# First modulation loaded by feature and summed on TensorE alone, with the first latent job folded into the opening phase

## What was changed

The host lays the first two modulation blocks out by feature: `ada_first[j]` is one contiguous 1 MB piece with all 1,024 rows of the 128 shift and 128 scale features of slice j. TensorE sums a slice with 16 one-column matmuls and VectorE no longer takes part in that sum. As soon as a slice's gain and bias are known, the slice is transposed, modulated and split, and the four latent jobs of group 0 take it in, two slices behind, accumulating in four PSUM banks at once; all this now lies in `phase_begin`. The eight key and value pieces are loaded and split there too, their splitting woven in from slice 5 on (high on ACT, rest on DVE), so that `phase_keys` starts group 0 at the key jobs. The latent job is 288 columns wide in place of 320: the swapped copy of the rotary columns is gone, and the rotation reads the two halves crosswise. `g1`, `b1` and the biases are computed in another but equal order. `SLOTS` and `F_RING` stay 2 and 3.

```diff
-LATW = KV_RANK + 2 * ROPE
+LATW = KV_RANK + ROPE
 def phase_begin(nc, T, R, A):
+    AHEAD = 2
+    ADA_SLOTS = 5
+    WEIGHTS = 8
+    SLOTS = 2
+    EARLY = 4
+        ada = s.sb("ada", [P, ADA_SLOTS, ROWS, 2, P])
+        sums = [A["ps_col"], A["ps"][:, 4, :]]
+        def low_rest(eng, engine, i):
+            eng.wait_ge(w_high, i + 1)
+            engine.tensor_tensor(weight_target(i, "l"), weight_raw(i), weight_target(i, "h").bitcast(F32), ALU.subtract).then_inc(w_low, 1)
         @block.sync
...
-            for n in range(SLOTS):
-                m, k = n // 4, n % 4 * 2
-                rows = T["w_ada"].rearrange("(p k) n -> p k n", k=KD)[:, k:k + 2, m * D:(m + 1) * D]
-                sp.dma_start(raw[:, n, :, :], rows).then_inc(raw_loaded[n], 16)
             for m in range(2):
                 sp.dma_start(lat_raw[:, lat_rows(m), :], T["w_lat"].rearrange("(k p) n -> p k n", p=P)[:, lat_rows(m), :]).then_inc(lat_loaded[m], 16)
+            def load_weights(i):
+                if i >= SLOTS:
+                    sp.wait_ge(w_low, i - SLOTS + 1)
+                sp.dma_start(weight_raw(i), key_columns(T, i)).then_inc(raw_loaded[i % SLOTS], 16)
+            for j in range(KD):
+                if j >= ADA_SLOTS:
+                    sp.wait_ge(mod_summed, j - ADA_SLOTS + 1)
+                sp.dma_start(ada[:, j % ADA_SLOTS, :, :, :].rearrange("p r m f -> p (r m f)"), T["ada_first"][j]).then_inc(ada_loaded[j % ADA_SLOTS], 16)
+                if EARLY <= j < EARLY + SLOTS:
+                    load_weights(j - EARLY)
+            for i in range(SLOTS, WEIGHTS):
+                load_weights(i)
         @block.scalar
...
+            for k in range(KD):
+                act.wait_ge(turn_read, k + 1)
+                nc.scalar.activation(h_h[:, k, :], h_f[:, k % F_RING, :], ACT.Copy).then_inc(turn_high, 1)
+                if k > EARLY:
+                    weight_high(k - EARLY - 1)
+            for i in range(KD - EARLY - 1, WEIGHTS):
+                weight_high(i)
         @block.vector
...
-            for n in range(DIRECT, SLOTS):
...
-                        own.step(nc.vector.scalar_tensor_tensor(out=partial[:, m, :], in0=raw[:, n, b, :], scalar=c_act[:, k + b:k + b + 1], in1=partial[:, m, :], op0=ALU.mult, op1=ALU.add))
...
+            for k in range(KD):
+                modulation(k)
+                dve.wait_ge(turned, k + 1)
+                at_least(dve, turn_low, k - F_RING + 1)
+                nc.vector.tensor_scalar(h_f[:, k % F_RING, :], ps_t[:, k % 2, :, :].rearrange("p a b -> p (a b)"), R["g1"][:, k:k + 1], R["b1"][:, k:k + 1], ALU.mult, ALU.add).then_inc(turn_read, 1)
+                if k > EARLY:
+                    low_rest(dve, nc.vector, k - EARLY - 1)
+            for i in range(KD - EARLY - 1, WEIGHTS):
+                low_rest(dve, nc.vector, i)
         @block.tensor
...
+            def latents(k):
+                pe.wait_ge(turn_low, k + 1)
...
+                for t in range(4):
+                    rows = slice(t * P, (t + 1) * P)
+                    mm = products(pe, ps[:, t, 0:LATW], h_h[:, k, rows], h_l[:, k, rows], A["wl_h"][:, k, :], A["wl_l"][:, k, :], k == 0, k == KD - 1)
...
+            for j in range(KD):
+                pe.wait_ge(ada_loaded[j % ADA_SLOTS], 16 * (j // ADA_SLOTS + 1))
+                at_least(pe, mod_taken, j - 1)
+                for r in range(ROWS):
+                    for m in range(2):
+                        mm = add(j, m, ada[:, j % ADA_SLOTS, r, m, :], c_act[:, r:r + 1], r == ROWS - 1)
+                mm.then_inc(mod_summed, 1)
...
+                for t in range(4):
+                    mm = pe.transpose(ps_t[:, j % 2, t, :], x[:, t, j * P:(j + 1) * P], R["ident"][:, :])
+                mm.then_inc(turned, 1)
+                if j >= AHEAD:
+                    latents(j - AHEAD)
+            for k in range(KD - AHEAD, KD):
+                latents(k)
 def phase_keys(nc, T, W, R, A):
...
-            for n in range(SLOTS, 2 * SLOTS):
+            for n in range(8, FIRST):
                 piece(n)
...
-            pool.wait_ge(w_low, 4)
-            for i in range(4, FIRST):
+            for i in range(8, FIRST):
                 weight_low(i)
...
-                own.step(nc.vector.tensor_tensor(lat[:, :, KV_RANK:LATW], lat[:, :, KV_RANK:LATW], table[:, :, :], ALU.mult))
-                own.step(nc.vector.tensor_tensor(lat[:, :, KV_RANK:KV_RANK + ROPE], lat[:, :, KV_RANK:KV_RANK + ROPE], lat[:, :, KV_RANK + ROPE:LATW], ALU.add))
+                half = ROPE // 2
+                nc.vector.tensor_tensor(turned_rope[:, :, 0:half], lat[:, :, KV_RANK + half:LATW], table[:, :, ROPE:ROPE + half], ALU.mult)
+                own.step(nc.vector.tensor_tensor(turned_rope[:, :, half:ROPE], lat[:, :, KV_RANK:KV_RANK + half], table[:, :, ROPE + half:2 * ROPE], ALU.mult))
+                own.step(nc.vector.tensor_tensor(lat[:, :, KV_RANK:LATW], lat[:, :, KV_RANK:LATW], table[:, :, 0:ROPE], ALU.mult))
+                own.step(nc.vector.tensor_tensor(lat[:, :, KV_RANK:LATW], lat[:, :, KV_RANK:LATW], turned_rope[:, :, :], ALU.add))
...
-            for k in range(KD):
-                turn_slice(0, k)
             for g in range(NG):
-                for t in range(4):
+                for t in range(4 if g else 0):
```

More of the change, by code:

```diff
@@ L129, in phase_begin @@
 def phase_begin(nc, T, R, A):
-    SLOTS = 8
-    PER_MOD = SLOTS // 2
-    DIRECT = 2
+    ROWS = KD
+    AHEAD = 2
[3 more added lines that the diff above has]
+    EARLY = 4
+    F_RING = A["h_f"].shape[1]
     with Scope(nc, "b") as s:
-        raw = s.sb("raw", [P, SLOTS, 2, D])
+        ada = s.sb("ada", [P, ADA_SLOTS, ROWS, 2, P])
         lat_raw = s.sb("lat_raw", [P, KD, LATW])
-        partial = s.sb("partial", [P, 2, D])
         zeros = s.sb("zeros", [P, P])
@@ L144, in phase_begin @@
         var, root, rstd, tmp = (s.sb(n, [P, 4]) for n in ("var", "root", "rstd", "tmp"))
-        ps_col = s.psum("ps_col", [P, 512])
+        gain0, bias0, shift = (s.sb(n, [P, KD]) for n in ("gain0", "bias0", "shift"))
+        x, h_f, h_h, h_l = A["x"], A["h_f"], A["h_h"], R["hq"]
+        ps, ps_t = A["ps"], A["ps_t"]
+        sums = [A["ps_col"], A["ps"][:, 4, :]]
         const_loaded = s.sem("const_loaded")
         x_loaded = [s.sem(f"x_loaded{t}") for t in range(4)]
-        raw_loaded = [s.sem(f"raw_loaded{i}") for i in range(SLOTS)]
+        ada_loaded = [s.sem(f"ada_loaded{j}") for j in range(ADA_SLOTS)]
         lat_loaded = [s.sem(f"lat_loaded{m}") for m in range(2)]
         c_sigmoid, c_made, ones_set = s.sem("c_sigmoid"), s.sem("c_made"), s.sem("ones_set")
-        var_made, root_made = s.sem("var_made"), s.sem("root_made")
-        partial_made, mod_summed = s.sem("partial_made"), s.sem("mod_summed")
+        var_made, root_made, xhat_made = s.sem("var_made"), s.sem("root_made"), s.sem("xhat_made")
+        mod_summed, mod_taken = s.sem("mod_summed"), s.sem("mod_taken")
         lat_high, lat_low = s.sem("lat_high"), s.sem("lat_low")
         dve_own = s.sem("dve_own")
+        turned, turn_read, turn_high, turn_low = (A[n] for n in ("turned", "turn_read", "turn_high", "turn_low"))
+        raw, raw_loaded, w_high, w_low = A["raw"], A["raw_loaded"], A["w_high"], A["w_low"]
         block = s.block()
@@ L159, in lat_rows, with weight_raw, weight_target @@
             return slice(m * (KD // 2), (m + 1) * (KD // 2))
+        def weight_raw(i):
+            return raw[:, i % SLOTS, :].rearrange("p (k n) -> p k n", k=KD)
+        def weight_target(i, half):
+            return A[f"w{'kv'[i // 4]}_{half}"][:, :, i % 4 * P:(i % 4 + 1) * P]
+        def low_rest(eng, engine, i):
+            eng.wait_ge(w_high, i + 1)
+            engine.tensor_tensor(weight_target(i, "l"), weight_raw(i), weight_target(i, "h").bitcast(F32), ALU.subtract).then_inc(w_low, 1)
         @block.sync
@@ L165, in _ @@
             for t in range(4):
-                sp.dma_start(A["x"][:, t, :], T["x"][t * P:(t + 1) * P, :]).then_inc(x_loaded[t], 16)
-            for n in range(SLOTS):
-                m, k = n // 4, n % 4 * 2
-                rows = T["w_ada"].rearrange("(p k) n -> p k n", k=KD)[:, k:k + 2, m * D:(m + 1) * D]
-                sp.dma_start(raw[:, n, :, :], rows).then_inc(raw_loaded[n], 16)
+                sp.dma_start(x[:, t, :], T["x"][t * P:(t + 1) * P, :]).then_inc(x_loaded[t], 16)
             for m in range(2):
                 sp.dma_start(lat_raw[:, lat_rows(m), :], T["w_lat"].rearrange("(k p) n -> p k n", p=P)[:, lat_rows(m), :]).then_inc(lat_loaded[m], 16)
-            for i, loaded in enumerate(A["raw_loaded"]):
-                sp.dma_start(A["raw"][:, i, :].rearrange("p (k n) -> p k n", k=KD), key_columns(T, i)).then_inc(loaded, 16)
+            def load_weights(i):
[10 more added lines that the diff above has]
+                load_weights(i)
         @block.scalar
@@ L185, in _, with weight_high @@
```

(105 more changed lines are left out.)

10 lines of the change are left out of this document (removed).

## The computation

```python
c_act = jax.nn.silu(c)
x = layer_norm(x, ln_in_g, ln_in_b)
mod = c_act @ w_ada[l] + b_ada[l]                  # (1024) @ (1024, 6144)
shift1, scale1, ... = jnp.split(mod, N_MOD, axis=-1)
h = x * (1.0 + scale1) + shift1
proj = h @ w_in[l]
sb_q, sb_k, sb_v, c_q, c_kv, k_rope = jnp.split(proj, split_at, axis=-1)
kv = rms_norm(c_kv, kv_norm_g[l]) @ w_ukv[l]
k_rot = apply_rope(k_rope, cos[None], sin[None])   # [x1*cos - x2*sin, x2*cos + x1*sin]
```

## Where the time went without the edit

| what | value |
|---|---|
| median of 3 runs | 951.36 us (949.9 to 1002.74) |
| the profiled execution | 950.85 us, span of the slowest core 949.3 us |
| PE / PEld busy | 83% / 71% of the span |
| DVE / ACT / POOL busy | 59% / 43% / 29% |
| splitting one 512 KB key weight piece | high part on ACT (L553) 1049 ns, rest on DVE (L769) 1350 ns |
| normalised x of group 0 ready | 20.5 us |
| last instruction of the opening phase / first transpose of the next | 50.2 us / 51.1 us |

### One profiled run, no edit

The page is one execution under the profiler, slowest core; times in us unless marked ns, Lnnn a source line. Parts: engine busy times, 40 slices in busy tenths (PEclk is TensorE's granted clock), DMA queues, the critical chain, the costliest instruction groups (busy, mean ns, idle before and its releaser), DMA issues. The chain is left out here.

```text
span 949.3 us, 14217 instructions; the slowest of 8 cores (935.1 to 949.3 us)
## 1 busy us (share of the span) xinstructions
PE 784.3 (83%) x4380; PEld 675.8 (71%) x4380; DVE 559.4 (59%) x813; ACT 404.4 (43%) x719; POOL 277.1 (29%) x159
## 2 busy tenths in 40 slices
PE   3569888999999998775687666899984798999993
PEld 3559768888987986575565554777773697999992
DVE  4552684577378375444699995777746436333335
ACT  1142234125124215443676762666643354555540
POOL 0154213014012105430464441000046665444420
PEclk9999989999999999797699997999998799999997
DMA  8945788358457377766996523452068454566501
GB/s 256 291 102 153 191 229 248 120 184 267 140 188 253 118 225 245 235 216 219 282 291 237 178 90 115 152 179 89 2 210 270 140 177 135 187 198 192 178 1 45
DMA packets 90201, 171.46 MB, mean 181 GB/s; under 512 B 4080, under 2 KB 55184, under 8 KB 87952
## 3 DMA queue, kind: packets, MB, share of 16 engines
q1 hardware_dynamic: 90128, 170.56, 57.4%
HBM read 129.38 MB, written 41.16 MB: 180 GB/s over the span
## 5 line engine op out<-in xcount | busy, mean ns | idle before, releaser
L1532 POOL TENSOR_TENSOR f_up_l<-f_up_raw,f_up_h 128x2048 fp32r<-128x2048 f32 x16 | 74.8, 4677 | 91.8 <-ACT f_up_h L1486 91.8
L1107 DVE TENSOR_TENSOR_SCAN s_left<-s_keep,s_left 128x512 f32<-128x512 f32 x48 | 81.9, 1707 | 3.0 <-ACT s_keep L1079 2.7
L1132 POOL TENSOR_TENSOR s_w<-s_sig,s_left 128x512 f32<-128x512 f32 x48 | 60.4, 1265 | 65.7 <-DVE s_left L1107 43.4
L1608 DVE TENSOR_TENSOR f_a_l<-f_act,f_a_h 128x256 fp32r<-128x256 f32 x32 | 29.0, 908 | 84.2 <-ACT f_a_h L1520 84.1
L669 POOL TENSOR_TENSOR r_hq<-k_h_f,k_h_h 128x512 fp32r<-128x512 f32 (+1 forms) x40 | 48.7, 1234 | 91.6 <-ACT k_h_h L563 91.5
L105 PE MATMUL f_ps_u<-r_wk,f_up_h 128*128 128x256 f32 x256 | 73.2, 286 | 0.1
L106 PE MATMUL f_ps_u<-r_wk,f_up_l 128*128 128x256 f32 x256 | 73.0, 285 | 0.0
L107 PE MATMUL f_ps_u<-r_wk,f_up_h 128*128 128x256 f32 x256 | 73.0, 285 | 0.0
L1571 DVE TENSOR_TENSOR f_down_l<-r_down_raw,f_down_h 128x2048 fp32r<-128x2048 f32 x18 | 47.6, 2645 | 38.9 <-ACT f_down_h L1491 38.9
L105 PE MATMUL k_ps<-k_h_h,k_wk_h 128*128 128x512 f32 (+1 forms) x160 | 59.8, 374 | 1.8 <-POOL r_hq L669 1.8
L107 PE MATMUL k_ps<-r_hq,k_wk_h 128*128 128x512 f32 (+1 forms) x160 | 59.5, 372 | 0.0
(11 more groups left out here) (255 smaller groups left out, 2285.2 us busy)
## 6 DMA issues: line engine op xcount, KB each, us to landing
a_raw<-w_ada SPq DMA_DIRECT2D x32, 512.0 KB, 5.0
k_scratch<-k_keys SPq DMA_DIRECT2D x32, 512.0 KB, 4.6
v_scratch<-k_vals SPq DMA_DIRECT2D x32, 512.0 KB, 4.7
l_vpair<-v_scratch SPq DMA_DIRECT2D x8, 2048.0 KB, 11.2
f_up_raw<-w_up SPq DMA_DIRECT2D x16, 1024.0 KB, 7.0
r_down_raw<-w_down SPq DMA_DIRECT2D x16, 1024.0 KB, 5.1
a_x<-x SPq DMA_DIRECT2D x16, 512.0 KB, 8.6
b_raw<-w_ada SPq DMA_DIRECT2D x8, 1024.0 KB, 21.7
```

Source lines behind the costliest of these rows:

```text
L1107: nc.vector.tensor_tensor_scan(left[:, 1 - tile, at:end][:, ::-1], kept, kept, left[:, 1 - tile, end:end + 1], ALU.mult, ALU.bypass).then_ ...
L1132: nc.gpsimd.tensor_tensor(w[:, n % W_RING, :], sig[:, n % SIG_RING, :], left[:, 1 - tile, j * TG + 1:(j + 1) * TG + 1], ALU.mult).then_inc ...
L1532: nc.gpsimd.tensor_tensor(up_l[:, i % SLOTS, :, :], up_raw[:, i % SLOTS, :, :], up_h[:, i % SLOTS, :, :].bitcast(F32), ALU.subtract).then_ ...
L1608: nc.vector.tensor_tensor(a_l[:, f % 3, :], act2[:, f % 2, :], a_h[:, f % 3, :].bitcast(F32), ALU.subtract).then_inc(al_made, 1)
```

## A guess before measuring

DMA bounds the start before the change, TensorE after it; key jobs 3 us later, 6 us less waiting and 3 us from the narrower latent job sum to about -6 us: 945 us, range 934 to 956.

## Measured

The edit cost 2.7% of the run time.

The changed kernel is slower: 1.0266 times the kernel before, 95% interval 1.022 to 1.031, or about 25 us; the executions compared took 974.9 to 979.3 us, those of the kernel before 949.9 to 952.8 us.

A forecast was written before the change was run, and what follows sets the result against it.

The forecast's parts named there:

- What bounds the start: Opening phase: DMA-bound before at about 309 GB/s; afterwards 1 MB of modulation arrives every 3.3 us and TensorE becomes the limit.
- The cost of a slice: Opening phase, TensorE: 16 sums at 0.215 us, four transposes, 12 latent matmuls, 6 to 7 us; latents end at 70 to 78 us.
- The pieces behind the latent job: Key and value pieces before the key jobs: splitting from slice 5, near 54 us; the eighth ready near 85 us.
- When the key jobs start: Group 0, behind the barrier: first key job at about 86 us, some 3 us later than before.
- What comes back behind: After the key jobs start: 6 us from less waiting and 3 us from the narrower latent job of groups 1 to 3.
- TensorE's waiting: Behind the key jobs' start: value weights ready, VectorE less behind, most of the 6.4 us rotary-transpose wait gone; 6 us saved.
- The narrower latent job: Latent job of groups 1 to 3: a tenth narrower, about 1 us saved in each, 3 us in all.
- The other side: Whole kernel: slow early sums, weights ending near 92 us and VectorE's lag kept give 957 us; slower by over 2%: chance 0.04.
- VectorE's lag: Key jobs: the load of group 1's x, moved there, would keep VectorE 6.4 us behind; part of the slower case.

## Looking back

### Why the prediction was wrong

The change was forecast at 945 us, faster by 6 us. It measured 2.7% slower, about 25 us. The main cause: the modulation sums, now all on TensorE, are 256 one-column instructions ahead of the first key job, 6.8 us in most of the eight slices and 51.9 us in all. With one row of eight summed, and nothing else changed, the kernel took 934.7 us beside 947.2 us of the kernel before on that chip, ratio 0.987 in place of 1.027.

- **What bounds the start, right in kind.** The forecast said that TensorE, no longer DMA, would limit the opening phase. It does: after the first slice is there it never waits for a load.
- **The cost of a slice: the step that failed.** The forecast took 16 instructions of 0.215 us for a slice's sum and 6 to 7 us for the slice. The pace was right, 0.213 us. The count was not: 16 calls of this fp32 matmul are 32 instructions. The profile before had shown it: its 64 rows of this kind stand for 32 calls in the source. So a sum takes 6.8 us, a slice with its transposes and latent matmuls 10.45 us, and the latent job ended at 99.2 us, not at 70 to 78 us. A run with four rows of eight, the 16 instructions that were counted, measured 1.006 of the kernel before: the doubled count is worth some 2% of the time, two thirds of the miss. On the core that ended last there the latent job ended at 76.3 us, as forecast, and the first key job began 10 us later than in the kernel before (91.6 and 81.7 us), where 3 us had been forecast.
- **The pieces behind the latent job, right in kind, late with it.** The forecast said that the key and value pieces would not ride free, that their splitting starts at slice 5, that a ring of two paces them, and that the barrier holds every key job until the eighth, 7 to 15 us behind the latent job. TensorE was idle for 16.5 us there, and for 15.2 us with four rows summed, so the wait itself was put somewhat short. The last piece moved with the slices: 114.7 us in place of 85 us. With the pieces loaded from the first slice on the idle time was 1.0 us and the ratio 1.015 in place of 1.027: this wait is worth about 1.1%, the second part of the loss.
- **When the key jobs start.** Forecast at 86 us, 3 us later than before; measured at 115.7 us, 34 us later than the 81.8 us of the kernel before (the forecast had read 83 us): 17.4 us because the latent job ends at 99.2 us, 16.5 us because of the pieces.
- **What comes back behind, right in sum, wrong in its parts.** Forecast 9 us; the stretch behind the first key job was 8.6 us shorter on the cores that were compared, 6.7 us in the mean over the cores. TensorE's waiting had been forecast to shrink by 6 us; it shrank by 2.7 us, as the wait before the rotary transpose went from 6.4 to 2.5 us and other waits grew by 1.2 us. The narrower latent job had been put at 3 us; a matmul's pace falls from 0.146 us at 320 columns to 0.131 us at 288, and with 96 of them in each of three groups that is an estimated 4.2 us, as much as the mean of busy TensorE fell. Alone in the kernel before the narrower job gave 5.9 us (0.994, 0.992 to 0.996), part of it ahead of the first key job, which came 3.7 us earlier.
- **The other side.** The forecast named the way it could be slower: TensorE at its slow early pace, the pieces late, and VectorE's lag kept. The first two came and the third did not; it was priced at 957 us with the pieces done near 92 us, not 114.7 us, so the range of 934 to 956 us was too narrow.

The pace is a second factor. The latent matmuls between the sums follow each other at 0.24 us, behind the last sum at 0.13 us, and the one-column instructions at 0.213 us, where some cores of the run with four rows summed went at 0.115 us. With one row summed most latent matmuls went at 0.13 us, but with the rows folded on VectorE, and only 4 one-column instructions a slice, they went at 0.24 us again. So it is shown that leaving sums out gives the time back; how much of that is their number and how much the pace that comes with it, no run separates, and what holds TensorE at the slow pace is not shown.

Moving the fold of the rows to VectorE did not undo the loss: 1.029, and 1.022 with the pieces early as well. Eight chained instructions of 256 elements cost VectorE 5.4 us a slice, and TensorE then waited for VectorE. These runs show a second limit of nearly the same size; the cause rests on the runs that left rows out.

### What to carry to other kernels

Count instructions in the profile, not calls in the source, before multiplying by a pace: the factor of two stood in the rows. When work is moved off a stage that waits for DMA, price what it costs on the engine that takes it, per piece, against the arrival time of a piece (here 6.8 us of sums against an estimated 3.3 us of load, 1 MB at the 318 GB/s that core 7 moved between 20 and 40 us). Work that is woven into a loop from a late step on, with a barrier behind it, becomes a tail; starting it with the first step cost one constant here and took 15 us off the start of the key jobs.

### What the runs showed of the hardware

TensorE's pace in the opening phase is not told by the granted clock of the rows. Stretches of the changed kernel (core 7), then of the run with the pieces from the first slice on; columns are PE, PEld, DVE, ACT, POOL busy, clock, DMA share, GB/s:

```profile
60.00:80.00 20.00, 20.00 (x94) 20.00 (x93) 4.19 (x9) 2.21 (x3) 2.55 (x2) 1.00 0.00 1
```

```profile
40.00:50.00 10.00, 10.00 (x61) 10.00 (x62) 2.90 (x6) 1.58 (x2) 1.28 (x1) 0.94 0.63 210
...
60.00:70.00 10.00, 10.00 (x47) 10.00 (x47) 2.83 (x5) 1.57 (x2) 1.28 (x1) 0.50 0.19 54
```

With the same mix of sums, transposes and latent matmuls TensorE ran 47 instructions in 10 us at a clock of 1.00 (2.4 GHz) in the one and at 0.50 (1.2 GHz) in the other; in the second the clock had fallen after a stretch with 61 in 10 us, and TensorE had not been idle since its first sum. Cores of one execution differ as well: with four rows of eight the 16 instructions of a sum took 1.84 us on one core and 3.41 us on another, whose first key job came 13 us later and whose span was 19 us longer. Both read a clock of 1.00 between 40 and 60 us, with 154 and 92 matmuls (core 0, then core 6; columns as above):

```profile
40.00:60.00 20.00, 18.44 (x154) 18.21 (x152) 9.39 (x22) 5.25 (x8) 5.17 (x5) 1.00 0.36 109
```

```profile
40.00:60.00 20.00, 20.00 (x92) 20.00 (x92) 5.52 (x13) 2.84 (x4) 3.81 (x3) 1.00 0.22 74
```

The slowest core sets the time.

VectorE's normalisation of the four x tiles took 2.98 us in the kernel before and 7.64 us in the changed one, where GpSimd splits the latent weights at the same time:

```profile
17.48 2.98 DVE L209 TENSOR_SCALAR a_x<-a_x,b_moments,b_rstd 128x1024 f32<-128x1024 f32 x4
```

```profile
17.78 7.64 DVE L264 TENSOR_SCALAR a_x<-a_x,b_moments,b_rstd 128x1024 f32<-128x1024 f32 x4
17.78 5.63 POOL L229 TENSOR_TENSOR r_wk<-b_lat_raw,r_wk 128x1152 fp32r<-128x1152 f32 x2 [16.37 <-ACT r_wk L209]
```

The two start together, and VectorE loses 4.7 us in the 5.6 us of GpSimd's work. (The two rows of the changed kernel are of core 3; core 7 has 7.64 us as well.) In the changed kernel the sums of the first slice hide it; with one row summed it held the first transposes for 5.6 us. The Trainium skill, "SBUF — State Buffer", section "SBUF: two separate sides", says that GpSimd and VectorE, where its instruction runs in a two-port mode or has two inputs in SBUF, share one pair of ports as an exclusive lock, which the one that starts first holds for its whole instruction. The loss of 4.7 us beside 5.6 us of GpSimd's work fits that; no row tells the mode of VectorE's instructions.
